# One layer of a neighbourhood-attention, gated-recurrence and sparse-expert block: modulation vectors as the stationary operand between the steps of the first normalization, row constants through DRAM, the output weight scaled during the recurrence, the router's steps spread over later tiles

## The chip, the cores and the metric

The program runs on the 8 cores of one Trainium2 chip. Each core handles two of the 16 batch elements by itself and no core waits for another. The metric is the device time of the slowest core in microseconds (us), as the median of several executions.

## The reference, cut to what matters

```python
mod = silu(c) @ w_mod + b_mod                      # 1024 x 6144 weight, one vector per batch element
sh_a, sc_a, ga_a, sh_f, sc_f, ga_f = split(mod, 6) # and the same for the context vector c_ctx
h  = rms(x, norm_mix) * (1 + sc_a) + sh_a          # x: 2048 tokens x 1024, ctx: 256 tokens x 1024
hc = rms(ctx, norm_mix) * (1 + csc_a) + csh_a
na_q, na_k, na_v, hg_q, hg_i, hg_ff, hg_fb, hg_g = split(h @ w_in)
na_out = neighbourhood_attention(na_q, na_k, na_v, hc)       # 8 heads of 64
hg_out = two_way_gated_recurrence(hg_*, hc) * silu(hg_g)     # 4 heads of 128
x = x + ga_a * (concat(na_out, hg_out) @ w_out)
h = rms(x, norm_ffn) * (1 + sc_f) + sh_f
gate = router(h @ w_grp + b_grp, h @ w_exp + b_exp)          # 4 groups of 4 experts, top 2 in one group
x = x + ga_f * sum_e gate[:, e] * (silu(h @ w1[e]) * (h @ w3[e])) @ w2[e]
out = rms(x, norm_final)
```

## The kernel before, in words

Every engine runs its own hand-written instruction list; the order in the code is the order on the engine, and semaphores carry each dependence. SyncE (SP) issues most DMAs, in the order of its own list. The stages of a core are:

- **p0**, once: constants are loaded, then `w_mod` comes in 12 pieces of 2 MB into two buffers `wst`. TensorE multiplies each piece as the stationary operand (blocks of 128x128, float32) by the three vectors `scT`, 32 matmuls of 3 columns per piece, and VectorE adds the bias into `modT`. From it come `A_a` and `A_f`, the scales of the two normalizations.
- For each of the two batch elements: **p1** loads 18 tiles of 128 tokens (16 of `x`, 2 of `ctx`) into four buffers `xst`; ScalarE squares and sums, VectorE builds a diagonal matrix `Dm` of the reciprocal norm, TensorE multiplies the eight blocks of a tile by it (which transposes and scales at once), and ScalarE or VectorE applies scale and shift in eight pieces of 128x128 (`hT`, `hcT`).
- **na**: 18 value projections (the first TensorE work of the stage, with the weight `wv`), stores of `vst` to DRAM and loads back as windows, then 64 steps of attention.
- **hg**: four heads of the recurrence in slots, `g` = 0 to 4 with 16 slots `s` each; at `g` = 4 no projection is left, only the backward chain of head 3 and its outputs. In slots 6 and 13 of `g` < 4 a 3 MB piece of expert weight is cast from DRAM to DRAM (`cast`).
- **pc**: `rep_dve` and `rep_pe` spread three rows (`gaA`, `Af`, `Bf`) over the partitions by a diagonal and a matmul with ones; the router's constant `crep` is built; `w_out` is loaded (`wo32`) and scaled into `wo` by eight VectorE instructions; then 16 tiles of output projection (`proj`), residual add `x1`, square and norm, transposes of `x1`, `t32` and, on GpSimd, the row `hx`. After each fourth tile the router runs: TensorE's logits (`LT`), their transpose (`L4`), VectorE's chain `route`, TensorE's ranks, the rest of `route`, and GpSimd's scatters of the rows to DRAM.
- Then the dispatch (`disp`), 81 expert blocks (**moe**, which starts with `rep_pe` and `rep_dve` of `gaF`), and the last sum and norm (**fin**).

`enter(E, stage)` makes an engine wait until all four compute engines have passed a stage; `claim` makes TensorE wait for the reader of a PSUM bank.

Of the kernel before, what the change touches and what calls it, by code (L numbers as in the profile page):

```python
# [127 lines left out]
def program(known, NB=2):  # L128
# [3 lines left out]
    with ExitStack() as es:  # L132
# [28 lines left out]
        hs_d = nc.dram_tensor("h_sorted", [16 * CAP, ROW], I32).ap()  # L161
        x1_d = nc.dram_tensor("x_mixed", [NB, SEQ, D], F32).ap()
# [5 lines left out]
        PE, ACT, DVE, POOL = sem("pe_done"), sem("act_done"), sem("dve_done"), sem("pool_done")  # L168
        CONST, ID16 = sem("const_loaded", 16), sem("ident16_loaded", 16)
        WMOD = [sem("wmod_loaded%d" % i, 16) for i in range(2)]  # L170
        XST = [sem("x_loaded%d" % i, 16) for i in range(4)]
# [8 lines left out]
        WO, GA = sem("wo_loaded", 16), sem("rows_loaded", 16)  # L180
        X1S = [sem("x1_stored%d" % i, 16) for i in range(3)]
# [50 lines left out]
        A = Arena(nc, "p0", base)  # L232
        wst = [A.take("wst%d" % i, [128, 8, 512], F32) for i in range(2)]

        A = Arena(nc, "p1", base)
        xst = [A.take("xst%d" % i, [128, D], F32) for i in range(4)]
        junk1 = A.take("junk1", [128, D], BF16)
        Dm1 = [A.take("Dm1_%d" % i, [128, 128], F32) for i in range(3)]
# [8 lines left out]
        wv = A.take("wv", [128, 8, 512], BF16)  # L247
        Vw = A.take("Vw", [128, 4, 8, 520], BF16)
# [4 lines left out]
        krot = A.take("krot", [128, 4, 1024], BF16)  # L253
        bias = [A.take("bias%d" % i, [128, 24 * 128], F32) for i in range(2)]
# [17 lines left out]
        sgt = [A.take("sgt%d" % i, [128, NT, 128], BF16) for i in range(2)]  # L272
        vt = [A.take("vt%d" % i, [128, NT, 128], BF16) for i in range(2)]
        vct = A.take("vct", [128, 2, 128], BF16)
# [4 lines left out]
        qe = [[A.take("qe%d%d" % (i, d), [128, SEQ], BF16) for d in range(2)] for i in range(2)]  # L279
        ke = [[A.take("ke%d%d" % (i, d), [128, SEQ], BF16) for d in range(2)] for i in range(2)]  # L280
        ee = [A.take("ee%d" % d, [128, 2, 16], F32) for d in range(2)]
        gin = [[A.take("gin%d%d" % (i, d), [128, 16], F32) for d in range(2)] for i in range(2)]
        cL = A.take("cL", [128, LC], F32)
        cB = A.take("cB", [128, LC + 16], F32)
        ckd = A.take("ckd", [128, 2, LC], BF16)
        cend = A.take("cend", [128, 1], F32)
# [17 lines left out]
        Dg = [A.take("Dg%d" % i, [128, 128], F32) for i in range(2)]  # L304
        xin = [A.take("xin%d" % i, [128, D], F32) for i in range(3)]
        x1 = [A.take("x1_%d" % i, [128, D], F32) for i in range(3)]
# [3 lines left out]
        wrp = A.take("wrp", [128, 8, 20], F32)  # L310
        crep = A.take("crep", [128, 20], F32)
# [18 lines left out]
        DgF = [A.take("DgF%d" % i, [128, 128], F32) for i in range(2)]  # L330
# [40 lines left out]
        def p0_sp(sp):  # L371
            for dst, src in ((ident32, ident_d), (tri, tri_d), (bmodT, bmodT_d), (nmixT, nmixT_d), (nffnT, nffnT_d),
                             (lbraw, lbT_d), (hgn, hgn_d), (scT, cT_d), (consts, idx_d)):
# [3 lines left out]
            for j in range(12):  # L377
                if j >= 2:
                    sp.wait_ge(*when(PE, "mod", j - 2))
                sp.e.dma_start(out=wst[j % 2][:], in_=wmod_d[:, j * 512:(j + 1) * 512].rearrange("(k p) n -> p k n", p=128)).then_inc(*done(WMOD[j % 2], j))  # L380

# [14 lines left out]
        def p0_pe(pe):  # L396
            pe.wait_ge(*when(ACT, "scT"))
            for j in range(12):
# [1648 lines left out]
```

## Time and profile before

| | us |
|---|---|
| median of 3 runs (lowest, highest) | 2708.87 (2696.57, 2735.01) |
| the profiled execution, its own time | 2724.07 |
| its span on core 3, the slowest | 2722.5 |
| its spans on the cores | 2660.3 to 2722.5 |

The profile is of core 3. Share of its span in which an engine was busy: TensorE 67%, VectorE 48%, ScalarE 36%, GpSimd 38%. The trace starts at the first instruction of the core; stage borders are read from it as times since then. In the first 182 us TensorE is in p0, at 254.7 us and 1100.8 us it begins na, at 871.7 us and 1708.1 us the output projection, at 1918 us the first expert block.

### The profile page before, as it was taken

Reading aid. Unit: us, or ns where it says so; the run is one execution under the profiler, and the core shown is the slowest. Engines: PE = TensorE matmul, PEld = TensorE weight load, DVE = VectorE, ACT = ScalarE, POOL = GpSimd, SP = SyncE. Lnnn points to the kernel's source line nnn. Section 1 sums busy time; section 2 is a strip of 40 time slices with the busy share of each in tenths; the row PEclk is TensorE's granted clock in tenths of the full one; section 3 lists DMA queues with packets and bytes.
Section 4 is the critical chain, followed back from the end, with each engine's and each line's share of the span. In section 5 each row is a group of like instructions: output and inputs, shape, how many; then the busy total and the mean of one; then the engine's idle time right before and its main releaser. Section 6 shows DMA issues by size and latency. Waiting matters only on the chain.

```text
span 2722.5 us, 49745 instructions; the slowest of 8 cores (2660.3 to 2722.5 us)
## 1 busy us (share of the span) xinstructions
PE 1822.5 (67%) x17376; PEld 1302.9 (48%) x17376; DVE 1310.1 (48%) x3197; ACT 982.9 (36%) x1918; POOL 1046.2 (38%) x1155
## 2 busy tenths in 40 slices
PE   7977766766755765767777665772788888887000
PEld 7975344545443325344445454331666666665000
DVE  0003477466575444277456665554333333333656
ACT  0007366555551326356556661330111111111222
POOL 0000455255450441265255551243244444442454
PEclk9999898878776887999877885885899999999555
DMA  6656532286863547632187654445465454434998
GB/s 159 151 128 198 124 108 77 32 105 91 113 94 109 163 132 195 173 106 83 42 111 103 94 86 124 135 152 185 174 232 173 164 183 152 168 116 155 306 332 307
DMA packets 109446, 396.89 MB, mean 146 GB/s; under 512 B 25357, under 2 KB 37901, under 8 KB 97936
## 3 DMA queue, kind: packets, MB, share of 16 engines
q0 software_dynamic: 44208, 191.24, 30.8%
q1 hardware_dynamic: 64992, 202.47, 23.7%
q8 instruction: 142, 2.33, 0.4%
q14 instruction: 104, 0.85, 0.1%
HBM read 575.19 MB, written 147.52 MB: 265 GB/s over the span
## 4 chain that ended last, share of the span: by engine, by line
PE 44%; DVE 14%; issue 11%; ACT 10%; DMA 10%; another core or an unknown queue 6%; POOL 2%; SPq 1%; DVEq 1%; ACTq 0%; POOLq 0%
PE ps L877 6%; PE ps L404 6%; PE ps L1430 5%; DMA yf<-y_pairs 4%; PE ps L1765 4%; PE ps L1780 3%; PE ps L888 3%; PE ps L1771 3%; PE ps L596 3%; DMA wx<-wexp_bf,widx 2%; PE ps L1445 2%; PE ps L607 1%; DVE sh L761 1%; DMA xst<-x 1%
## 5 line engine op out<-in xcount | busy, mean ns | idle before, releaser
L1791 ACT ACTIVATE sa<-ps 128x512 f32<-128x512 f32 x81 | 48.4, 598 | 487.3 <-PE ps L1771 251.9
L877 PE MATMUL ps<-hT,hgw 128*128 128x512 bf16 x768 | 207.0, 423 | 2.0 <-ACT mixT L738 2.0
L1827 DVE TENSOR_TENSOR uT<-sa,ps 128x256 bf16<-128x256 f32 x162 | 62.6, 419 | 295.4 <-ACT sa L1791 238.5
L1771 PE MATMUL ps<-hTb,wx 128*128 128x128 bf16 x2592 | 174.4, 220 | 41.9 <-issue 40.8
L1722 POOL DMA_INDIRECT y_pairs<-ysb,yidx x81 | 81.6, 1008 | 292.3 <-DVE hTb L1810 124.9
L1771 PEld LDWEIGHTS ps<-hTb,wx 128*128 128x128 bf16 x2592 | 151.2, 98 | 55.5 <-issue 55.2
L1780 PE MATMUL ps<-wx,uT 128*128 128x512 bf16 x648 | 154.9, 381 | 33.9 <-DVE uT L1827 28.7
L404 PE MATMUL ps<-scT,wst 128*128 128x3 f32 x768 | 164.0, 353 | 18.1 <-DMA wst<-w_mod 18.1
L1630 POOL TENSOR_TENSOR hx<-t,Bf 128x1024 bf16<-128x1024 f32 x32 | 75.1, 2352 | 258.7 <-ACT junk L1471 134.4
L1765 PEld LDWEIGHTS ps<-hTb,wx 128*128 128x128 bf16 x2592 | 156.6, 100 | 33.8 <-issue 17.5
L404 PEld LDWEIGHTS ps<-scT,wst 128*128 128x128 f32 x768 | 163.9, 333 | 18.0 <-issue 18.0
L1765 PE MATMUL ps<-hTb,wx 128*128 128x128 bf16 x2592 | 163.8, 223 | 12.1 <-DMA wx<-wexp_bf,widx 9.0
L1312 DVE SCALAR_TENSOR_TENSOR Ws<-Ws,gin,ps 128x128 f32<-128x128 f32 x240 | 83.5, 348 | 174.0 <-PE ps L1115 106.2
L596 PE MATMUL ps<-hT,wqk 128*128 128x512 bf16 x512 | 138.1, 405 | 42.8 <-DVE rec L832 40.5
L710 ACT ACTIVATE Pt<-S 128x384 bf16<-128x384 f32 (+1 forms) x256 | 139.0, 582 | 66.7 <-DVE S L819 65.6
L766 POOL TENSOR_TENSOR sh<-sh,ropeS_s 128x512 f32<-128x512 f32 x64 | 81.4, 1271 | 203.0 <-DVE rec L832 120.8
L819 DVE SCALAR_TENSOR_TENSOR S<-ps,bias 128x384 f32<-128x384 f32 (+1 forms) x256 | 146.9, 616 | 3.7 <-PE ps L641 2.5
L1430 PE MATMUL ps<-wo,mixT 128*128 128x512 bf16 x512 | 132.7, 420 | 19.7 <-DVE wo L1516 19.7
L888 PE MATMUL ps<-hgw,hT 128*128 128x128 bf16 x2048 | 137.0, 230 | 7.7 <-issue 7.3
L1901 POOL TENSOR_TENSOR xf<-xf,ysum 128x1024 f32<-128x1024 f32 x32 | 102.1, 3190 | 103.9 <-DVE ysum L1888 103.9
L888 PEld LDWEIGHTS ps<-hgw,hT 128*128 128x128 bf16 x2048 | 128.7, 104 | 8.4 <-issue 8.3
L993 POOL TENSOR_TENSOR dm<-Bx 128x512 f32<-128x512 f32 x64 | 68.5, 1070 | 150.5 <-DVE Bx L970 150.5
(260 smaller groups left out, 4174.9 us busy)
## 6 DMA issues: line engine op xcount, KB each, us to landing
wexp_bf<-w_exp POOLq DMA_DIRECT2D x16, 3072.0 KB, 28.6
yf<-y_pairs SPq DMA_DIRECT2D x32, 1024.0 KB, 13.7
wst<-w_mod SPq DMA_DIRECT2D x12, 2048.0 KB, 10.7
bias<-biasg SPq DMA_DIRECT2D x16, 1152.0 KB, 5.3
xst<-x SPq DMA_DIRECT2D x32, 512.0 KB
xin<-x SPq DMA_DIRECT2D x32, 512.0 KB
x_mixed<-x SPq DMA_DIRECT2D x32, 512.0 KB
xf<-x_mixed SPq DMA_DIRECT2D x32, 512.0 KB, 10.3
```

The source lines that it names most:

```text
L404: i = pe.e.matmul(pb[:, cc * 8:cc * 8 + 3], wst[j % 2][:, k, cc * 128:(cc + 1) * 128], scT[:, k, :], start=k == 0, stop=k == 7)
L596: i = pe.e.matmul(pb, w[:, k, c0:c0 + 128], hT[:, k, tile * 512:(tile + 1) * 512], start=k == 0, stop=k == 7)
L710: act.e.activation(Pt[hh][:, s % 4, 0:nl * 128], S32[(2 * s + hh) % 4][:, 0:nl * 128], AF.Exp).then_inc(*done(ACT, "exps", b, j, s, hh))
L819: dve.e.scalar_tensor_tensor(S32[u % 4][:, 0:nl * 128], bank(2 * (s % 2) + hh)[:, 0:nl * 128], 0.125, bias[n % 2][:, at:at + nl * 128], AL ...
L877: o = pe.e.matmul(pb, w[:, k, :], hT[:, k, t512(i)], start=k == 0, stop=k == 7)
L888: o = pe.e.matmul(pb[:, ti * 128:(ti + 1) * 128], lhs, w[:, k, :], start=k == 0, stop=k == 7)
L1312: dve.e.scalar_tensor_tensor(Ws[dr][(i + 1) % 4][:], Ws[dr][i % 4][:], gin[h % 2][dr][:, c:c + 1], bank(3)[:, (c % 4) * 128:(c % 4 + 1) * ...
L1430: o = pe.e.matmul(pb[:, nh * 512:(nh + 1) * 512], mixT[:, kc, i * 128:(i + 1) * 128], wo[:, kc, nh * 512:(nh + 1) * 512], start=kc == 0, s ...
L1765: o = pe.e.matmul(bank(t % 2)[:, fc * 128:(fc + 1) * 128], w[:, k * 512 + fc * 128:k * 512 + (fc + 1) * 128], h[:, k, :], start=k == 0, st ...
L1771: o = pe.e.matmul(bank(2 + hf)[:, (fc % 2) * 128:(fc % 2 + 1) * 128], w[:, 4096 + k * 512 + fc * 128:4096 + k * 512 + (fc + 1) * 128], h[: ...
L1780: o = pe.e.matmul(bank(6 + nh), uT[t % 2][:, kc, :], w[:, 8192 + kc * 1024 + nh * 512:8192 + kc * 1024 + (nh + 1) * 512], start=kc == 0, s ...
L1901: pool.e.tensor_tensor(xf[i % 3][:], xf[i % 3][:], ysum[i % 2][:], ALU.add).then_inc(*done(POOL, "x2", i))
```

## The change

Seven things, all shown in the diff or the rows below it:

1. The modulation is computed with the vectors `scT` (3 columns) stationary and `w_mod` moving, 8 matmuls of 512 columns per piece, followed by a copy (`mrow`) and four small transposes. There are three `wst` buffers, in another place in memory. The pieces 0 to 9 are worked on between the chunks of p1 of the first batch element, 10 and 11 in that of the second.
2. p1 has eight `xst` buffers and goes by chunks of four tiles. VectorE scales the tile in place, TensorE transposes it, and each of 8 blocks of a chunk is evicted in one instruction of 512 columns, ScalarE and VectorE in turn.
3. The row constants are transposed once, stored to a DRAM tensor `mod_rows`, and later loaded to all partitions by a DMA each (`row`). `rep_dve` and `rep_pe` are gone, for `gaF` as well.
4. `gaA` and `wo32` are loaded once `last_gates` is passed, which is about the start of `g` = 4. VectorE scales blocks 4 to 7 of `wo` in slots 6, 8, 10 and 11, GpSimd blocks 0 to 3 in slots 6, 8, 10 and 12.
5. The router's constant is computed by 8 matmuls in slot 6 of `g` = 4.
6. In pc the logits, the transposes by token, `route`, the new function `place` (the second part of the old `route`) and the ranks stand at different tiles of the loop, up to three tiles after the one they stood at.
7. SyncE waits for the stores of `mod_rows` before it stores the first `vst`.

```diff
+        def mod_pe(pe, j):
+            pe.wait_ge(*when(WMOD[j % 3], j))
+            claim(pe, [6 + j % 2], (DVE, ("modT", j)))
+            for k in range(8):
+                i = pe.e.matmul(bank(6 + j % 2)[0:3, :], scT[:, k, :], wst[j % 3][:, k, :], start=k == 0, stop=k == 7)
+            i.then_inc(*done(PE, "mod", j))
+        def mod_turn(pe, j):
+            pe.wait_ge(*when(ACT, "mrow", j))
+            for cc in range(4):
+                i = pe.e.transpose(bank(6 + j % 2)[:, cc * 8:cc * 8 + 3], mrow[j % 2][:, cc * 128:(cc + 1) * 128], ident32[0:3, 0:3])
...
+        def p1_turn(pe, b, c):
+            for k in range(8):
+                key = p1_key(b, c, k)
+                claim(pe, [key], (DVE if k % 2 else ACT, ("p1h", b, c, k)))
+                for i in four(c):
+                    pe.wait_ge(*when(DVE, "p1x", b, i))
+                    o = pe.e.transpose(bank(key)[:, (i % 4) * 128:(i % 4 + 1) * 128], xst[i % 8][:, k * 128:(k + 1) * 128], ident32[:])
...
         def p1_act(act, b):
...
+            for i in four(0):
+                p1_square(act, b, i)
+            if b == 0:
+                mod_keep(act, 0)
+            for i in four(1):
+                p1_square(act, b, i)
...
+            for c in range(5):
+                p1_keep_act(act, b, c)
...
+            rows_store(sp, b)
+            sp.wait_ge(*when(ROWS, b, 1))
...
+        def last_gates(E, b):
+
+            E.wait_ge(*when(DVE, "qe", b, 3, 1, 3))
+            E.wait_ge(*when(ACT, "gin", b, 3, 1))
+            E.wait_ge(*when(PE, "s0", b, 3, 1))
+            E.wait_ge(*when(DVE, "ohn", b, 2, 0))
...
+            if s in (6, 8, 10, 11):
+                wo_scale(dve, DVE, b, {6: 4, 8: 5, 10: 6, 11: 7}[s])
...
+        def wo_scale(E, by, b, k):
+            last_gates(E, b)
+            E.wait_ge(*when(WO, b))
+            E.wait_ge(*when(GA, b, "a"))
...
         def pc_sp(sp, b):
-            enter(sp, ("hg", b))
+            last_gates(sp, b)
+            sp.wait_ge(*when(ROWS, 0, 1))
+            sp.e.dma_start(out=gaA[:], in_=row(b, 0)).then_inc(*done(GA, b, "a"))
             sp.e.dma_start(out=wo32[:], in_=wout_d.rearrange("(k p) n -> p k n", p=128)).then_inc(*done(WO, b))
...
+                if i - 2 < NT and i % 4 == 1 and i > 2:
+                    logits(pe, b, (i - 2) // 4)
+                if i - 3 < NT and i % 4 == 2 and i > 3:
+                    by_token(pe, b, (i - 3) // 4)
+                if i - 6 >= 0 and i % 4 == 1 and i > 6:
+                    rank(pe, b, (i - 6) // 4)
```

SyncE's queue in the first stage, before: the last two pieces of `w_mod`, then the first tiles of p1 (`xst`).

```order
L380 DMA wst_73<-w_mod 128x8x512
L380 DMA wst_74<-w_mod 128x8x512
L447 DMA xst_75<-x 128x1024
L447 DMA xst_76<-x 128x1024
L447 DMA xst_77<-x 128x1024
```

And now, from the last of the first eight tiles on:

```order
L506 DMA xst_81<-x 128x1024
L392 DMA wst_94<-w_mod 128x8x512
L392 DMA wst_95<-w_mod 128x8x512
L506 DMA xst_74<-x 128x1024
L506 DMA xst_75<-x 128x1024
L506 DMA xst_76<-x 128x1024
L506 DMA xst_77<-x 128x1024
L392 DMA wst_96<-w_mod 128x8x512
L392 DMA wst_94<-w_mod 128x8x512
L506 DMA xst_78<-x 128x1024
```

The tiles of x now stand between the pieces of `w_mod`; pieces 3 and 4 follow tile 7, pieces 5 and 6 follow tile 11.

VectorE in `g` = 4 of the recurrence, before, slots 6 and 7 (`hss` is the sum of squares, `ohn` the normed output of a quarter):

```order
L1325 TENSOR_TENSOR At_175<-ps,tri 64x2x64 x2
L1333 TENSOR_REDUCE hss_182<-hsqb 128x4
L1342 SCALAR_TENSOR_TENSOR ohn_180<-ps,hss_182,sgt_131 128x128 x4
L1333 TENSOR_REDUCE hss_181<-hsqb 128x4
L1342 SCALAR_TENSOR_TENSOR ohn_179<-ps,hss_181,sgt_131 128x128 x4
```

And now:

```order
L1572 COPY shf<-modT 128x1024
L1573 TENSOR_TENSOR wrp<-wr_63,A_f 128x160
L1509 TENSOR_REDUCE hss_187<-hsqb 128x4
L1587 SCALAR_TENSOR_TENSOR wo<-wo_190,hgn,gaA 128x1024
L1518 SCALAR_TENSOR_TENSOR ohn_185<-ps,hss_187,sgt_156 128x128 x4
L1509 TENSOR_REDUCE hss_186<-hsqb 128x4
L1518 SCALAR_TENSOR_TENSOR ohn_184<-ps,hss_186,sgt_156 128x128 x4
```

The first scaling of `wo`, which waits for the loads of `wo32` and `gaA`, stands between the first sum and the first normed output.

TensorE in pc at the first router group, before (L1430 projection, L1437 transposes of `x1`, L1445 logits, L1450 transposes by token, L1456 to L1460 ranks):

```order
L1437 MATMUL ps<-ident_45,x_1_197 128x128 x8
L1445 MATMUL ps<-x1T_186,wrp 20x512 x8
L1450 MATMUL ps<-ident_45,LT 128x20 x4
L1456 MATMUL ps<-M_221,tri_69 128x16 x2
L1458 MATMUL ps<-M_221,one_70 128x16
L1456 MATMUL ps<-M_221,tri_69 128x16
L1458 MATMUL ps<-M_221,one_70 128x16 x2
L1456 MATMUL ps<-M_221,tri_69 128x16
L1458 MATMUL ps<-M_221,one_70 128x16 x3
L1460 MATMUL ps<-M_221,one_70 128x16 x4
L1430 MATMUL ps<-wo,mixT 128x512 x16
```

And now (L1622 projection, L1629, L1644, L1650, L1658 likewise):

```order
L1644 MATMUL ps<-x1T_191,wrp 20x512 x8
L1622 MATMUL ps<-wo,mixT 128x512 x16
L1629 MATMUL ps<-ident_45,x_2_204 128x128 x8
L1650 MATMUL ps<-ident_45,LT 128x20 x4
L1622 MATMUL ps<-wo,mixT 128x512 x16
L1629 MATMUL ps<-ident_45,x_0_202 128x128 x8
L1622 MATMUL ps<-wo,mixT 128x512 x16
L1629 MATMUL ps<-ident_45,x_1_203 128x128 x8
L1622 MATMUL ps<-wo,mixT 128x512 x16
L1629 MATMUL ps<-ident_45,x_2_204 128x128 x8
L1644 MATMUL ps<-x1T_192,wrp 20x512 x8
L1658 MATMUL ps<-M_225,tri_69 128x16 x2
```

Between the logits and the transposes by token there is now one tile's projection, and between these and the ranks there are three tiles and the next group's logits.

## Rows read from the trace of the kernel before

**Rows 1.** Chain of work, first 300 us: start, length, what

```profile
18.06 163.98 PE ps L404 x768
...
254.72 15.40 PE ps L607 x64
```

**Rows 2.** Chain of work, 760 to 880 us: first recurrence's end

```profile
834.32 0.61 ACT mixT L1245
...
871.74 8.44 PE ps L1430 x30
```

**Rows 3.** TensorE in time, first router group of the first pc

```profile
898.72 7.04 PE L1445 MATMUL ps<-x1T,wrp 128*20 128x512 f32 x16
...
913.59 0.20 PE L1456 MATMUL ps<-M,tri 128*128 128x16 bf16 x2 [6.61 <-DVE rt L1589]
...
913.97 6.48 PE L1430 MATMUL ps<-wo,mixT 128*128 128x512 bf16 x16
920.28 1.04 PE L1437 MATMUL ps<-ident,x 128*128 128x128 f32 x8
921.16 3.62 PE L1430 MATMUL ps<-wo,mixT 128*128 128x512 bf16 x16
```

**Rows 4.** Chain of work, 1630 us on: second recurrence's end, pc, moe

```profile
1670.67 0.61 ACT mixT L1245
...
1708.07 8.84 PE ps L1430 x32
...
1836.57 1.08 PE ps L1437 x8
...
1896.08 19.89 DMA hrow<-h_sorted,hidx
```

**Rows 5.** Stretches: length, busy of five engines, granted clock, DMA share, GB/s

```profile
12.00:17.00 5.00, 0.00 (x0) 0.00 (x0) 0.00 (x0) 2.27 (x4) 0.00 (x0) 1.00 0.99 301
120.00:182.00 62.00, 62.00 (x291) 61.94 (x291) 2.42 (x16) 0.00 (x0) 0.00 (x0) 1.00 0.45 120
1033.00:1038.00 5.00, 1.35 (x6) 1.38 (x7) 1.02 (x4) 3.98 (x7) 3.84 (x4) 0.50 1.03 312
...
800.00:820.00 20.00, 10.26 (x88) 8.22 (x88) 11.16 (x34) 4.69 (x10) 10.05 (x18) 0.56 0.70 106
840.00:845.00 5.00, 3.63 (x15) 2.83 (x13) 2.23 (x7) 0.00 (x0) 0.00 (x0) 0.50 0.99 331
930.00:946.00 16.00, 11.67 (x44) 4.14 (x42) 5.22 (x13) 6.05 (x14) 12.70 (x10) 0.93 0.99 278
```

**Rows 6.** DMA issues: count, size written, median us to landing

```profile
wexp_bf<-w_exp POOLq DMA_DIRECT2D x16, 3072.0 KB, 28.6
...
wst<-w_mod SPq DMA_DIRECT2D x12, 2048.0 KB, 10.7
...
wo<-w_out SPq DMA_DIRECT2D x2, 4096.0 KB, 15.9
...
nfrep<-nfin_row SPq DMA_DIRECT2D x1, 512.0 KB, 5.7
```

**Rows 7.** SyncE in time: the first loads of the second p1

```profile
1027.85 45.73 SPq L447 DMA_DIRECT2D xst<-x  x14
```

**Rows 8.** Chain of work from 1000 us: value projections of the second na

```profile
1100.80 15.61 PE ps L607 x64
```

**Rows 9.** ScalarE, VectorE, GpSimd in time, singly, around 800 and 1000 us

```profile
800.76 0.22 ACT L1015 ACTIVATE gin<-gin 128x16 f32<-128x16 f32 x1 [0.93 <-POOL gin L1011]
...
816.54 0.69 DVE L1333 TENSOR_REDUCE hss<-hsqb 128x4 f32<-128x512 f32 x1
...
1000.41 2.65 DVE L1537 SCALAR_TENSOR_TENSOR t<-x,rstd,Af 128x1024 f32<-128x1024 f32 x1 [0.98 <-ACT rstd L1475]
...
999.63 2.35 POOL L1630 TENSOR_TENSOR hx<-t,Bf 128x1024 bf16<-128x1024 f32 x1 [1.72 <-DVE t L1537]
```

**Rows 10.** One line's instructions: `wo` scaling on VectorE, min/median/max ns

```profile
L1516 DVE SCALAR_TENSOR_TENSOR wo<-wo,hgn,gaA x8: 1279/1280/1280, 866.7 to 1706.6; 128x1024 bf16<-128x1024 f32 x8
```

More of the change, by code:

```diff
@@ new lines, in p1_dve @@
+            if b:
+                enter(dve, before(b))
+            for i in range(8):
+                p1_scale(dve, b, i)
+            if b == 0:
+                for j in range(4):
+                    mod_dve(dve, j)
+                dve.wait_ge(*when(DVE, "modT", 3))
+                for n in range(3):
+                    dve.e.scalar_tensor_tensor(A_a[:, :, n], modT[:, 8:16, n], 1.0, nmixT[:], ALU.add, ALU.mult).then_inc(*done(DVE))
+                V.here(DVE, "A_a")
+            for c in range(5):
+                p1_keep_dve(dve, b, c)
+                for i in four(c + 2) if c < 3 else ():
+                    p1_scale(dve, b, i)
+                if b == 0 and c:
+                    mod_dve(dve, 3 + c)
+                if b and c in (2, 3):
+                    mod_dve(dve, 8 + c)
@@ L487, in p1_dve @@
+            if b == 0:
+                mod_dve(dve, 8)
+                mod_dve(dve, 9)
+                dve.wait_ge(*when(DVE, "modT", 9))
+                dve.wait_ge(*when(CONST, "all"))
+                for n in range(NB):
+                    dve.e.scalar_tensor_tensor(A_f[:, :, n], modT[:, 32:40, n], 1.0, nffnT[:], ALU.add, ALU.mult).then_inc(*done(DVE))
+                V.here(DVE, "A_f")
+            rows_dve(dve, b)
             V.here(DVE, "end", ("p1", b))
         def p1_pe(pe, b):
-            enter(pe, before(b))
@@ L491, in p1_pe @@
[L491 to L497 removed]
+            if b:
+                enter(pe, before(b))
@@ L1462, in pc_pe, with logits @@
-            V.here(PE, "end", ("pc", b))
+                if i - 2 < NT and i % 4 == 1 and i > 2:
[4 more added lines that the diff above has]
+                    rank(pe, b, (i - 6) // 4)
+            V.here(PE, "end", ("pc", b))
+        def logits(pe, b, q):
+            pe.wait_ge(*when(ACT, "x1T", b, 4 * q + 3))
+            pe.wait_ge(*when(DVE, "wrp", b))
+            claim(pe, [6], (ACT, ("LT", b, q)))
+            for k in range(8):
+                o = pe.e.matmul(bank(6)[0:20, :], wrp[:, k, :], x1T[q % 2][:, k, :], start=k == 0, stop=k == 7)
+            o.then_inc(*done(PE, "LT", b, q))
@@ L1841, in fin_sp @@
             stored(sp, NB - 1)
-            sp.e.dma_start(out=nfrep[:], in_=nfin_d.partition_broadcast(128)).then_inc(*done(NFIN, "all"))
+            sp.e.dma_start(out=nfrep[:], in_=nfin_d.partition_broadcast(128)).then_inc(*done(NFIN))
+            for b in range(NB):
+                sp.e.dma_start(out=gaF[b][:], in_=row(b, 3)).then_inc(*done(NFIN, "all" if b else "first"))
             for i in range(3):
```

434 lines of the change are left out of this document (263 added, 171 removed).

## The prediction

> **What bounds the kernel now.** I read the chain of work first, because the busy shares (TensorE 67%, no other over half) say that no engine is full over the whole span. Up to the first value projection the chain is one long piece of TensorE: 164 us of modulation matmuls of 3 columns, then p1, and na starts at 254.7 us [rows 1]. Between the end of each recurrence and the first output projection lies a stretch without any of the big work: 834.3 + 0.6 to 871.7 and 1670.7 + 0.6 to 1708.1, so 36.8 us each time [rows 2, 4]. In it `rep_dve` and `rep_pe` hand 24 diagonals to and fro, and the eight scalings of `wo` follow. Third, TensorE's own rows in pc: logits end at 905.8, the next projection starts at 914.0, and 6.6 us of that is waiting for VectorE's `route`; that projection then takes 6.48 us instead of 3.62 [rows 3]. This happens after the first three of four groups of each element. The stages between (na, hg up to `g` = 4) and the last third (moe, fin) are not touched, except at their borders. I work the sum out against the profiled execution (2724.1 us, span 2722.5) and take the 15 us to the median off at the end.
>
> **Front of the first element (na starts at 254.7 now).** Two paths. *Transfers:* ten pieces of w_mod are 21.0 MB, 18 tiles of x and ctx 9.4 MB. While several loads are queued the core's DMA moves 301 to 331 GB/s with a busy share near 1, against 120 GB/s in the modulation stage, where one load at a time waits for TensorE [rows 5]. So 30.4 MB at 320 is 95 us. wv and the first two wqk are cast on the way by GpSimd's queue: 2.1 MB written; the nearest cast row is 3.1 MB in 28.6 us [rows 6], so 20 us more. With 4 us for start and constants that is 119 us if never idle. It will be idle: tiles 8 to 11 wait for the transposes of chunk 0, which stand behind piece 3 on TensorE, and piece 3 was queued behind tile 7. I count 14 us of such holes: 133 us. After the last piece come its 8 matmuls, four transposes, `A_f` and the row transposes, 7 + 5 us: 145 us. *TensorE:* the nearest row to the new matmul is the router's, which also moves 512 float32 columns over a narrow stationary: 8 take 7.04 us (16 records, two for each) [rows 3]. Piece 3 lands at about 62 us (6.3 MB + 4.2 MB + 2.1 MB at 320, and the cast, and 4); after it come pieces 3 to 9, 7 x 7.04 = 49 us, 144 transposes at 1.04/8 [rows 3] = 19 us, and some 9 us in which a chunk waits for its evictions: 139 us. The two are so close that they will not overlap cleanly; waits also lower the clock, as after the router's wait. I take 150 us, a gain of 105. Bounds: 135 us (gain 120), and 200 us (gain 55) if all seven pieces run at twice 7.04 and the transposes too. Nothing hides if this fails, it is all ahead of na.
>
> **Front of the second element.** Now 1027.85 to 1100.8, 73 us [rows 7, 8]. Here the change adds work: pieces 10 and 11, 4.2 MB, stand in SyncE's queue ahead of tiles 12 to 17, and on TensorE in front of chunks 2 and 3. Transfers: (9.4 + 4.2) MB at 320 = 43 us, the eight last scatters (2.1 MB, 312 GB/s beside the first loads [rows 5]) 7, the casts 20, start 2, and about 4 idle, since ScalarE now squares all of tiles 0 to 7 ahead of its first eviction. That is 76, and behind the last tile 5 us of transposes, evictions and rows: 81, a loss of 8 (0 to 18; the upper end with slow matmuls).
>
> **From the recurrence to pc.** All `rep` work and the scalings leave the 36.8 us; the scalings, 4 x 1.28 [rows 10], and `shf` and `wrp` (about 1.3 by the same 1024 columns) go into `g` = 4 on VectorE. What is late next is wo32. `last_gates` opens when `gin` is done, at 801.0 [rows 9]; the 4.2 MB took 15.9 us when nothing else ran [rows 6], so 817.4 at the earliest. But a cast is in flight then: from 800 to 820 the DMA is busy 0.70 of the time at 106 GB/s [rows 5], 14 us of its time. Behind that wo32 comes at 830. I take 826, nearer to this end as the cast's queue is already filled. VectorE reaches its first scaling when the sum ends at 817.2 [rows 9] and stands there for 9 us; behind it queue both normed outputs, on which TensorE's transposes, and the masks for the last four chunks, on which its outputs wait. So the recurrence ends 9 + 5.1 + 1.3 = 15.4 us later, less 1 us of waits absorbed, and a projection follows at once: gain 36.8 - 14.4 = 22. GpSimd's four scalings (2.35 each by its 1024-column row [rows 9]) end by 836 and are hidden as long as wo32 comes before 840. In one place VectorE's `t32` took 2.65 instead of 1.28 while GpSimd's add ran [rows 9]; if all four scalings suffer so, 5.5 us more. Bounds of the gain: 12 to 30. Twice: 44.
>
> The Trainium skill (GPSIMD Engine Reference, section Specifications) says that GpSimd's way to SBUF is shared with VectorE and contends with VectorE instructions in a two-port mode or with two SBUF inputs. The long `t32` agrees. By that rule only the scalings would be hit, not the sums and normed outputs, and the sum would move by some 2 us an element. The skill (DMA: Bandwidth & Descriptors, section Queues, rings and completion order) also says that each DMA engine takes packets from the queues in turn, which speaks against loading wo32 beside a cast: by it both finish near the sum of their times, the 830 of the upper bound, and the gain is 18.
>
> **pc.** Now 128.5 us from the first projection to the last tile's transposes [rows 4]. With no wait for `route`: 16 tiles of about 4.4 (0.88 between the starts of transposes and projection, then 3.5) = 70, three logits of 7.04 = 21, three small groups 2.4, slow first tiles 2: 95.8 us. On VectorE `route` is some 6 us long and stands behind tile 4q+6; TensorE has two PSUM pairs, so 8 us pass until it needs the sum of the next tile: hidden. `place` waits for the ranks, which stand behind the next group's logits, and ends about when the projection after them does: hidden too. The cover is thin on the DMA side: an element's tiles in, x1 out and scattered rows out are 25 MB, which at the 278 GB/s of a stretch with scatters [rows 5] are 91 us, nearly the whole stage. I add 5 us for that, and 2 in the tail, where `place` of group 2 now stands ahead of `route` of group 3. Gain 128.5 - 95.8 - 7 = 26, bounds 10 and 32. Twice: 52.
>
> **The rest.** gaF's matmuls lay beside the wait for the first gathered rows, 19.9 us [rows 4]: no gain, and two broadcast loads more in that stretch, +2 (0 to 6). SyncE's wait for the stored rows, with the vst stores and windows queued behind it and ScalarE's vst buffers behind those: +1 per element (0 to 3).
>
> Sum: -105 + 8 - 44 - 52 + 2 + 2 = -189. 2724 - 189 = 2535, less 15: **2520 us**.
>
> **The rivals.**
> 1. *The front runs at the lower clock.* The holes between pieces keep TensorE at 1.2 GHz; the projection after the router's wait (6.48 for 3.62) speaks for it, the granted clock of 1.00 through the modulation stage [rows 5] against it, though that stage had no holes. na starts at 200 or later: 2520 + 50 = 2570, and a few more in the second element: 2575.
> 2. *The DMA becomes the bound of pc and of the second front.* 278 GB/s with scatters against 331 without speaks for it. pc gains 20 instead of 52 and the second front loses 18: 2562.
> 3. *Both:* 2617.
> 4. *The loads still go one at a time.* SyncE's list is one queue, and each buffer's wait blocks what stands behind it, so the rate stays near 130 GB/s. The eight tiles and three pieces ahead of the first wait speak against it. The front then takes 235 us and the second 105: 2520 + 85 + 24 = 2629. This is also the case in which the change does not do what it says.
> 5. *The broadcast rows are slow, and the kernel is slower than before.* A `row` load reads one 4 KB line 128 times; gaA stands ahead of wo32, Af and Bf ahead of the first residual add, six loads on the path. It decides when a load costs over 32 us (189/6); at 45 us each the time is 2760. The load of the same form, nfrep, landed in 5.7 us [rows 6].
>
> **How the numbers follow.** Chances: my forecast 0.66, rivals 0.13, 0.12, 0.03, 0.05, 0.01. My own case reaches from 2475 (all terms near their good ends) to about 2560; the range must take in rivals 1 and 2 with their own spread: **2475 to 2600**, which leaves out rivals 3, 4 and 5 and the tails. A measurement of this kernel can tell about 2% (54 us) from no change. Faster by more than that means below 2655: all but rival 5 and the tail of 4: 0.97, within 2% 0.02, slower 0.01.
>
> **What the changed profile would show.** The first value projection at 150 us, with DMA near 300 GB/s through most of what is ahead; at 200 and a clock of half, rival 1. The second na 81 us after the first load of its p1, with holes in front of chunks 2 and 3. In `g` = 4 a VectorE wait of 9 us on wo's load and the first projection at once after the last ohn's transposes. In pc no wait of TensorE for VectorE's `route`, and 103 us from first projection to last transposes; waits of `x1` on xin or on stores mean rival 2. I would be wrong if the wide float32 matmuls with 3 stationary columns cost much more than the router's, or if chunk evictions hold TensorE more than 9 us in all.

## The result, and the profile after

The changed kernel takes 2593.89 us (median of 4 runs, 2588.86 to 2612.96) against 2721.94 us for the kernel before in the same comparison; the ratio is 0.957, with a 95% interval from 0.947 to 0.968. It is faster by 128 us, where I had forecast 189. The direction was right and the range (2475 to 2600) holds the time, but the point was 74 us too low. The profiled execution took 2588.86 us, its span is 2587.2 us on core 1.

Three of the runs below have a wide spread, since one die ran at a lower clock in some of their executions; they stand without a ratio, and their stretches are read from cores that were not touched by it. For numbers 5, 7 and 8 the comparison with the kernel before counts as unclear although their intervals lie below 1: in it the kernel before ran from 2693.78 to 2862.17 us. For these the stretches say more than the whole time.

Both kernels were later profiled once more on one and the same chip (labels c1_before and c2_after below). There the starts of the same instructions, averaged over the eight cores, give this table. "Gates" is the start of the last `gin` exponential, "transposes" the last `x1` transpose of an element.

| stretch | before | after | difference | my term |
|---|---|---|---|---|
| start to first value projection | 254.7 | 158.0 | -96.7 | -105 |
| to the gates of element 0 | 550.6 | 541.6 | -9.0 | +1 |
| to the first output projection | 70.9 | 61.2 | -9.8 | -22 |
| to the last transposes | 128.7 | 119.8 | -8.9 | -26 |
| to the second value projection | 97.7 | 116.3 | +18.7 | +8 |
| to the gates of element 1 | 540.5 | 540.5 | 0.0 | +1 |
| to the first output projection | 71.0 | 58.3 | -12.7 | -22 |
| to the last transposes | 129.1 | 120.1 | -9.0 | -26 |
| to the first expert block | 81.3 | 86.0 | +4.8 | +2 |
| experts | 547.7 | 541.0 | -6.6 | 0 |
| last sum and norm | 220.4 | 219.9 | -0.5 | 0 |
| sum | 2692.6 | 2562.7 | -129.8 | -189 |

The projection stage is short of its term by 34 us, the way to it by 21.5, the second front by 10.7 (9.7 with the +1 counted there), the first front by 8.3, the dispatch by 2.8. Some 18 us came for nothing that I had forecast.

**The front**, the chain of waits of core 1 from the start to the first value projection, which answers to [rows 1]; columns are start, length, what:

```profile
10.33 5.22 SPq L385
15.59 15.18 SPq L385
...
43.97 13.52 DMA xst<-x
...
60.97 9.79 PE ps L451 x16
...
71.96 7.04 PE ps L451 x16
...
120.08 9.22 PE ps L451 x16
...
160.63 4.42 PE ps L779 x10
```

A piece of the modulation costs 7.04 us, to the hundredth what the router's row had said [rows 3], but 9.3 to 9.8 us in stretches whose granted clock was 0.71 to 0.75. The chain begins on SyncE: behind three loads of 2 MB each (and one small one), the issue of a 4 KB constant took 15.18 us, and the first tile of x was issued only at 38.8. What a late tile does to TensorE shows in its own instructions (L451 is the matmuls of a piece, L463 the transposes of a piece before; in brackets the idle time ahead and what ended it):

```profile
34.44 9.40 PE L451 MATMUL ps<-wst,scT 128*3 128x512 f32 x16 [10.19 <-DMA wst<-w_mod]
53.17 0.56 PE L463 MATMUL ps<-ident,mrow 3*128 3x3 f32 x4 [9.32 <-ACT mrow L458]
60.97 9.79 PE L451 MATMUL ps<-wst,scT 128*3 128x512 f32 x16 [7.25 <-DVE modT L470]
71.96 7.03 PE L451 MATMUL ps<-wst,scT 128*3 128x512 f32 x16 [0.86 <-DVE modT L470]
```

and in VectorE's ahead of the one at 60.97:

```profile
59.55 0.75 DVE L548 TENSOR_SCALAR xst<-xst,rstd 128x1024 f32<-128x1024 f32 x1 [0.17 <-DVE rstd L545]
60.22 0.60 DVE L470 TENSOR_SCALAR modT<-ps,bmodT 128x3 f32<-128x3 f32 x4
```

The three matmul groups are those of pieces 1, 2 and 3. Piece 2 had landed at 40.8 us. Ahead of it TensorE transposes piece 0, whose copy `mrow` stands in ScalarE's list behind the squares of four tiles of x. Then its matmuls need the PSUM bank of piece 0, which VectorE empties (`modT`) only when it has scaled all eight tiles of x, and the last of them landed at 57.5. So TensorE stood through most of the time from 43.8 to 61.0, and piece 3, landed at 63.7, began at 71.96.

The second hole is in the busy time of the engines in stretches of 10 us (granted clock, DMA share and rate at the end):

```profile
60.00:70.00 10.00, 9.03 (x15) 1.58 (x16) 0.82 (x5) 0.00 (x0) 0.00 (x0) 0.67 0.82 287
70.00:80.00 10.00, 8.65 (x30) 2.17 (x28) 1.17 (x8) 1.17 (x2) 0.00 (x0) 1.00 0.00 0
80.00:90.00 10.00, 10.00 (x51) 4.87 (x50) 4.11 (x12) 3.93 (x6) 0.00 (x0) 1.00 0.40 113
```

At 0 GB/s SyncE stands at the wait for chunk 0's transposes, with the next piece of `w_mod` queued behind that wait.

**From the gates to the projection**, the chain of core 1, which answers to the stretch of [rows 2] and [rows 4]:

```profile
703.88 0.22 ACT gin L1187
...
704.59 34.59 DMA wo<-w_out
...
739.70 0.06 DVE wo L1587
...
742.83 1.13 DVE ohn L1518 x4
...
761.21 4.00 PE ps L1622 x9
```

and VectorE's instructions there, with the idle time ahead of one in brackets:

```profile
720.47 0.68 DVE L1509 TENSOR_REDUCE hss<-hsqb 128x4 f32<-128x512 f32 x1
739.70 3.11 DVE L1587 SCALAR_TENSOR_TENSOR wo<-wo,hgn,gaA 128x1024 bf16<-128x1024 f32 x1 [18.55 <-DMA wo<-w_out]
742.83 1.13 DVE L1518 SCALAR_TENSOR_TENSOR ohn<-ps,hss,sgt 128x128 bf16<-128x128 f32 x4
```

The wait of VectorE that I had put at 9 us is 18.6, and 21.7 in the second element. The projection does follow the recurrence at once.

**In the projection stage** the wait for `route` of [rows 3] is gone, and another has come. The instructions of core 1 around the first one, from the time line:

```profile
804.11 1.04 PE L1629 MATMUL ps<-ident,x 128*128 128x128 f32 x8
804.98 3.62 PE L1622 MATMUL ps<-wo,mixT 128*128 128x512 bf16 x16
808.66 0.23 DVE L1777 TENSOR_TENSOR M<-M,M 128x64 bf16<-128x64 f32 x1
808.91 1.29 DVE L1716 TENSOR_TENSOR x<-ps,xin 128x512 f32<-128x512 f32 x2
810.29 1.06 ACT L1672 ACTIVATE junk<-x 128x1024 bf16<-128x1024 f32 x1 [7.11 <-DVE x L1716]
812.03 1.06 ACT L1684 ACTIVATE x1T<-ps 128x512 f32<-128x512 f32 x2
813.24 1.94 PE L1629 MATMUL ps<-ident,x 128*128 128x128 f32 x8 [4.64 <-ACT rt L1697]
814.97 4.87 PE L1622 MATMUL ps<-wo,mixT 128*128 128x512 bf16 x16
```

Read it backwards. TensorE's transposes at 813.24 need their PSUM pair, of which there is one; the transposes of 804.11 lie in it until ScalarE evicts them at 812.03. That eviction stands in ScalarE's list behind the square of the next tile, the square waits for the sum, and the sum waits behind VectorE's routing, 7.5 us from 801.40 to 808.89. (The profile books the wait under `rt` L1697, the instruction behind that eviction in ScalarE's list; the two end 0.1 us apart.) TensorE was ready at 808.6, so it stands for 4.6 us, and then 1.94 and 4.87 us are paid for work that takes 1.04 and 3.62.

### The profile page after: what moved, and what is told of

Its sections match the earlier page's. It is cut to its first block, busy times and chain, and to the rows that moved or that the text cites. A ratio compares the mean times of both kernels' runs of the same rounds, so it can differ in the third digit from the quotient of the medians.

```text
span 2587.2 us, 47474 instructions; the slowest of 8 cores (2490.0 to 2587.2 us)
## 1 busy us (share of the span) xinstructions
PE 1680.5 (65%) x16438; PEld 1093.8 (42%) x16438; DVE 1299.7 (50%) x2982; ACT 962.7 (37%) x1826; POOL 1065.7 (41%) x1163
## 4 chain that ended last, share of the span: by engine, by line
PE 42%; DMA 17%; DVE 15%; issue 11%; ACT 8%; POOL 3%; SPq 3%; another core or an unknown queue 1%; DVEq 1%; ACTq 0%; POOLq 0%
PE ps L1049 6%; DMA yf<-y_pairs 5%; PE ps L1964 5%; PE ps L1970 4%; PE ps L1979 4%; DMA wx<-wexp_bf,widx 4%; PE ps L1060 3%; PE ps L1622 3%; DMA wo<-w_out 3%; DMA xst<-x 3%; PE ps L768 3%; PE ps L451 2%; PE ps L1644 2%; PE ps L779 2%; DVE sh L933 1%
## 5 line engine op out<-in xcount | busy, mean ns | idle before, releaser
L1964 PE MATMUL ps<-hTb,wx 128*128 128x128 bf16 x2592 | 165.8, 224 | 22.7 <-DMA wx<-wexp_bf,widx 18.6
L1964 PEld LDWEIGHTS ps<-hTb,wx 128*128 128x128 bf16 x2592 | 158.0, 101 | 45.4 <-issue 30.1
L938 POOL TENSOR_TENSOR sh<-sh,ropeS_s 128x512 f32<-128x512 f32 x64 | 81.4, 1272 | 204.7 <-DVE rec L1004 120.8
L1970 PEld LDWEIGHTS ps<-hTb,wx 128*128 128x128 bf16 x2592 | 153.5, 100 | 15.1 <-issue 13.7
L1622 PE MATMUL ps<-wo,mixT 128*128 128x512 bf16 x512 | 126.4, 405 | 1.9 <-ACT mixT L1419 1.9
L451 PE MATMUL ps<-wst,scT 128*3 128x512 f32 x192 | 99.8, 681 | 38.2 <-DMA wst<-w_mod 30.1
L1552 POOL TENSOR_SCALAR Tf<-Ws,gin 128x128 bf16<-128x128 f32 x128 | 75.3, 603 | 112.2 <-DVE Ws L1488 75.3
## 6 DMA issues: line engine op xcount, KB each, us to landing
wexp_bf<-w_exp POOLq DMA_DIRECT2D x16, 3072.0 KB, 30.6
```

The lines of the kernel that those rows point to most:

```text
L451: i = pe.e.matmul(bank(6 + j % 2)[0:3, :], scT[:, k, :], wst[j % 3][:, k, :], start=k == 0, stop=k == 7)
L1622: o = pe.e.matmul(pb[:, nh * 512:(nh + 1) * 512], mixT[:, kc, i * 128:(i + 1) * 128], wo[:, kc, nh * 512:(nh + 1) * 512], start=kc == 0, s ...
L1964: o = pe.e.matmul(bank(t % 2)[:, fc * 128:(fc + 1) * 128], w[:, k * 512 + fc * 128:k * 512 + (fc + 1) * 128], h[:, k, :], start=k == 0, st ...
L1970: o = pe.e.matmul(bank(2 + hf)[:, (fc % 2) * 128:(fc % 2 + 1) * 128], w[:, 4096 + k * 512 + fc * 128:4096 + k * 512 + (fc + 1) * 128], h[: ...
```

## The experiments

Runs of e1 to e4 are on one chip, e5 to e8 on another, the last three on a third.

**1. The eviction ahead of the square (e1_evict_first).**

```diff
 def pc_act(act, b):
     for i in range(NT + 4):
+        # evict x1T of tile i - 1
         # square of tile i, its norm
-        # evict x1T of tile i - 1
```

> The changed kernel, but in the output-projection stage ScalarE evicts the transposes of tile i-1 (x1T) before it squares tile i, instead of after. Theory: three times per element TensorE's transposes wait because their one PSUM pair is freed by an eviction that stands behind the next square in ScalarE's list, and that square waits for a sum that stands behind VectorE's 7.5 us of routing; the stall is 4.6 us (9.1 at the last), and the work behind it runs slow, in all about 6 us of the 120. Expected: from the first projection to the last transposes 102 to 107 us instead of 120 in both elements, wait of the transposes for ScalarE gone, time 25 to 36 us less than the changed kernel's (about 2563). Rival (the transfers bound this stage): the transposes then wait for the sums and the sums for xin or x1 stores, 117 to 120 us as now, no change of time.

Measured: projection stage 111.6 and 112.8 us on core 1, 110.0 and 110.1 on core 0, with 120.5 and 120.0, 118.3 and 118.7 in the changed kernel. The waits of TensorE there, first of the changed kernel, then of this one (total, times, longest):

```profile
PE ps L1629 <- ACT rt L1697: 18.6, 3, 9.1
```

```profile
PE ps L1629 <- DVE x L1716: 14.8, 4, 8.2
```

The wait for ScalarE is gone and the stage is 7 to 9 us shorter, but 3 to 6 us over the 107 at which my expectation ended: now the transposes wait for the sum itself, which still stands behind the routing, 8.2 us at the last tile. No wait of VectorE for xin has come up, so the rival is out. The median of its 4 runs (2640.05, 2599.77 to 2870.38) has no ratio.

**2. The last cast later (e2_cast_later).**

```diff
-if g < 4 and s in (6, 13):
+if g < 4 and s in (6, 13) and (g, s) != (3, 13):
     cast(pool, 8 * b + 2 * g + (s == 13))
 if g == 4 and s in (6, 8, 10, 12):
     wo_scale(pool, POOL, b, s // 2 - 3)
+    if s == 12: cast(pool, 8 * b + 7)
```

> The changed kernel, but the last of the eight expert-weight casts of each element is issued by GpSimd behind its last scaling of the output weight instead of in slot 13 of the last head. Theory A (the cast in flight stretches the load of the output weight): the load lands 20 to 25 us after its issue instead of 34.6 and 38.6, VectorE's wait in the recurrence falls from 18.6 and 21.7 to 6 to 10 us, gates to first projection from 57 and 61 us to 45 to 50, some 20 us in all less, unless the cast then slows the projection stage's loads. Theory B (the rows and the first tiles of x, 2.6 MB queued right behind the load, stretch it): 32 us or more, as now.

Measured: 2571.97 us, ratio 0.935 (0.923 to 0.946). Gates to projection 43.1 and 39.7 us on core 1, less than the 45 to 50 expected. The loads between 690 and 745 us (KB each, us to landing), first of the changed kernel, then of this one:

```profile
wo<-w_out SPq DMA_DIRECT2D x1, 4096.0 KB, 34.6
wexp_bf<-w_exp POOLq DMA_DIRECT2D x1, 3072.0 KB, 30.6
gaA<-mod_rows SPq DMA_DIRECT2D x1, 512.0 KB, 23.0
```

```profile
wo<-w_out SPq DMA_DIRECT2D x1, 4096.0 KB, 20.3
gaA<-mod_rows SPq DMA_DIRECT2D x1, 512.0 KB, 6.3
```

Theory A holds (in the second element the load took 16.8 us). What the load gained the cast takes back in part from the next stage, which grew to 128.7 and 123.1 us; VectorE's sums have a wait that was not there:

```profile
DVE x L1718 <- DMA xin<-x: 10.2, 1, 10.2
```

**3. The other loads held back (e3_loads_behind_wo).**

```diff
     sp.e.dma_start(out=wo32[:], in_=...).then_inc(*done(WO, b))
+    sp.wait_ge(*when(WO, b))
     for i in range(NT):
```

> The changed kernel, but SyncE holds the first three tiles of x and the rows Af and Bf until the output weight has landed. Theory B (these 2.6 MB stretch its load): it lands after 26 to 29 us instead of 34.6 and 38.6, VectorE's wait falls by some 8 us each, but the first sum may wait for its tile. Theory A (only the cast does): 34 us or more as now, and the first sums later by up to 5 us.

Measured: 2613.44 us, ratio 0.950 (0.936 to 0.964); gates to projection 58.7 and 61.7 us. The output weight landed after 35.9 us, with nothing queued behind it:

```profile
wo<-w_out SPq DMA_DIRECT2D x1, 4096.0 KB, 35.9
wexp_bf<-w_exp POOLq DMA_DIRECT2D x1, 3072.0 KB, 28.7
Af<-mod_rows SPq DMA_DIRECT2D x1, 512.0 KB, 6.1
```

Theory B is out: loads queued later on the same queue don't delay an earlier one, a cast on the other queue does.

**4. VectorE's scalings at the end (e4_scale_at_end).**

```diff
-if s in (6, 8, 10, 11):
-    wo_scale(dve, DVE, b, {6: 4, 8: 5, 10: 6, 11: 7}[s])
+if s == 15:
+    for k in range(4, 8): wo_scale(dve, DVE, b, k)
```

> The changed kernel, but VectorE's four scalings of the output weight stand together at the end of the recurrence (slot 15) instead of in slots 6, 8, 10 and 11; GpSimd's stay. Theory: the loss is VectorE standing at its first scaling with the normed outputs and masks queued behind it, not the transfer as such. Gates to end of recurrence were 33.5 us before the change, the load takes 35 to 38 us, then GpSimd's four scalings 10 us: first projection 46 to 50 us after the gates instead of 57 and 61, VectorE's wait 1 to 5 us, 20 us in all less than the changed kernel. Rival: the recurrence is held by something else as well (GpSimd or TensorE at a low clock) and the projection starts where it does now, or later by the 5 us of scalings.

Measured: gates to projection 49.8 and 47.9 us on core 1, 47.2 and 42.9 on core 0. The chain of core 1:

```profile
701.74 35.39 DMA wo<-w_out
...
740.67 9.93 DVE wo L1588 x3
750.84 9.33 PE ps L1623 x32
```

So moving VectorE's scalings out of the recurrence gave 7.5 us of core 1's 57.3, and 13 of the second element's 61.3, although the load took 35.4 and 33.6 us, about as long as before; what an early load gives on top is in number 7. Three scalings took 9.93 us, 3.3 each, with GpSimd's four beside them. The median of its 4 runs is 2631.18 (2571.5 to 2694.64), too wide for a verdict.

**5. The front's queue (e5_front_order).**

```diff
 for j in range(3): mod_load(sp, j)
-# tri, nffnT, hgn, consts, wr32, brrep
 for i in range(8): x_load(sp, b, i)
 mod_load(sp, 3); mod_load(sp, 4)
+mod_load(sp, 5)
+# tri, nffnT, hgn, consts, wr32, brrep
 for i in four(2): x_load(sp, b, i)
-mod_load(sp, 5)
 mod_load(sp, 6)
```

> The changed kernel with SyncE's queue in another order in the front: the six small constants that nobody needs there stand behind the first eight tiles of x and pieces 3 to 5 instead of ahead of them, and piece 5 stands ahead of tiles 8 to 11. Theory: the front misses its 150 us by two holes, x tiles issued at 38.8 to 44.5 us because the small loads ahead of them took up to 15 us each to issue, and 14 us with an idle DMA (70 to 84 us) while SyncE waits for chunk 0's transposes with piece 5 queued behind the wait. Expected: tiles of x issued by 33 us, the idle stretch under 7 us, first value projection at 148 to 154 us instead of 154 to 160.6 on the same core. Rival: the front is bound by TensorE, whose wide matmuls with three stationary columns took 99.8 us for 12 pieces, 8.3 each, and the first projection stays within 3 us of 160.

Measured: 2619.15 us, ratio 0.968 (0.960 to 0.977), no sign of a gain in the whole; but the first value projection came at 146.7, 153.0 and 149.8 us on cores 0, 1 and 6. On core 6 the tiles of x were issued from 10.14 us on (all eight by 35.6), and the idle stretch is filled:

```profile
10.14 25.46 SPq L502 DMA_DIRECT2D xst<-x  x8
```

```profile
60.00:70.00 10.00, 9.14 (x22) 1.85 (x21) 0.61 (x4) 0.59 (x1) 0.00 (x0) 0.88 0.42 134
70.00:80.00 10.00, 9.51 (x53) 5.06 (x52) 3.99 (x15) 3.15 (x5) 0.00 (x0) 1.00 0.81 229
```

Over the eight cores the first value projection came at 149.2 us, against 157.4 and 156.9 in numbers 6 and 7, which ran on the same chip with the old order: the order of one queue was the 8 us that the front missed. About 4 of them are there before piece 2: its matmuls begin at 57.02 on core 6 here and at 60.86 in number 7. The run changes two things at once (the constants, and piece 5 ahead of the wait) and doesn't part them further. In the whole the gain can't be told apart with two runs: cores 6 and 7 spent 130.2 and 130.8 us between the last transposes and the second value projection, the other six 108.8 to 113.8, and I don't know why.

**6. The router back in its place (e6_old_router).**

```diff
-if i - 2 < NT and i % 4 == 1 and i > 2: logits(...)
-if i - 3 < NT and i % 4 == 2 and i > 3: by_token(...)
-if i - 6 >= 0 and i % 4 == 1 and i > 6: rank(...)
+t = i - 2
+if t >= 0 and t % 4 == 3: logits(...); by_token(...); rank(...)
 # route and place on VectorE at t = i - 2, scatters at i - 3
```

> The changed kernel with the router's steps (logits, transposes by token, routing, ranks, scatters) back at the tiles of the loop at which they stood before. It tells what the delay of the router gave at all. My sum had 26 us for the whole stage per element. Theory: the wait that it took away (6.6 us of TensorE three times) came back as the 4.6 us wait for the eviction, so the delay gave only the difference: first projection to last transposes 126 to 131 us instead of 120, time 12 to 22 us more than the changed kernel. Rival: the stage is bound by something that the router's place does not touch, 120 us as now, or shorter.

Measured: projection stage 128.6 and 128.2 us on core 0. TensorE's waits there:

```profile
PE ps L1657 <- DVE M L1772: 22.2, 3, 7.7
```

The same core of the changed kernel (second profile) has 120.2 and 119.6. So moving the router gave 8.5 us an element, not 26. And it cost: averaged over cores 0 to 3, the stretches behind it were 109.1 and 78.8 us here, 114.4 and 85.5 there. Over both elements the delay gave 17 us and took back 12. So the 12 to 22 us that I expected on the whole time don't show in the stretches; these come from two chips, and the median, 2675.97 (2598.06 to 2686.64), has no ratio.

**7. The casts five slots earlier (e7_casts_early).**

```diff
-if g < 4 and s in (6, 13):
-    cast(pool, 8 * b + 2 * g + (s == 13))
+if g < 4 and s in (1, 8):
+    cast(pool, 8 * b + 2 * g + (s == 8))
```

> The changed kernel with the eight expert-weight casts of an element five slots earlier (slots 1 and 8 of each head instead of 6 and 13), so that the last lands before the gates open. With the last cast behind the scalings the load of the output weight fell from 35 to 19 us but the projection stage grew by 3 to 8 us, its x tiles landing late beside the cast. Theory: here both are free: gates to first projection 40 to 44 us instead of 57 and 61, projection stage 120, 25 to 35 us in all less than the changed kernel. Rival: the earlier casts hold up the loads of the heads' weights on the same queue and the recurrence itself gets longer by as much.

Measured: 2559.48 us, ratio 0.946 (0.938 to 0.955). Gates to projection 39.6 and 40.9 us on core 6 (the table's stretch is 61.2 and 58.3), projection stage 120.3 and 120.8. The rival is out: from the first value projection to the gates it is 544.0 and 537.0 us in the mean of the cores, with 541.6 and 540.5 in the table. The load:

```profile
wo<-w_out SPq DMA_DIRECT2D x1, 4096.0 KB, 16.5
gaA<-mod_rows SPq DMA_DIRECT2D x1, 512.0 KB, 5.2
```

16.5 us is what the load took alone before the change [rows 6], and 40 is close to the 70.7 - 22 - 9 = 40 us that my sum gives with no wait of VectorE.

**8. Four edits together (e8_combined):** numbers 1, 5 and 7, and `route` cut in two.

```diff
 # VectorE, tile i
 t = i - 3
 if 0 <= t < NT and t % 4 == 3: route(dve, b, t // 4)    # up to rt_d
+t = i - 4
+if 0 <= t < NT and t % 4 == 3: route2(dve, b, t // 4)   # the rest
```

> Four edits together on the changed kernel: x1T evicted ahead of the next square, casts in slots 1 and 8, the front's queue order, and VectorE's routing cut in two, its second part behind the next tile's sum (so a sum waits behind some 4 us at a time instead of 7.5). Expected by my reading: front 150, gates to projection 42, projection stage 103 to 107 us instead of 120 with no wait of the transposes over 1 us, sum 2587 - 8 - 2 x 17 - 2 x 15 = 2515 or so on the chip of the changed kernel's profile; ratio to the kernel before 0.92 to 0.935. Rival: with the stalls gone the transfers or the clock take over and less than half of it is seen.

Measured: 2513.18 us (2509.99 to 2558.89), ratio 0.932 (0.925 to 0.939), the fastest median of all. It is faster than the kernel before; the changed kernel did not run beside it, but the two intervals (0.925 to 0.939, and 0.947 to 0.968 for the changed kernel) don't meet. Averages over the eight cores: front 148.5, gates to projection 39.7 and 40.3, projection stage 104.5 and 105.1, all as expected. One part missed: I had expected no wait of the transposes over 1 us, and on core 7 TensorE still waits for the sums up to 3.1 us:

```profile
PE ps L1629 <- DVE x L1716: 7.0, 3, 3.1
```

No run has the cut of `route` alone; the stage is 6 to 7 us shorter than with number 1's edit alone (111 us).

**9. Both kernels on one chip (c1_before, c2_after).**

> The kernel before once more, for a second profile beside one of the changed kernel on the same chip. The two profiles so far differ by 21 us in the expert stage on their slowest cores (585.4 and 564.5), which the change does not touch. If that is a difference between cores and chips, the expert stages of the two kernels here agree within 10 us core by core; if the changed kernel really gives the experts 20 us, it shows again.

> The changed kernel once more, on the chip of the run before. Stages as in its first profile: front 154 to 161 us, gates to projection 54 to 62, projection stage 118 to 121; the expert stage within 10 us of the kernel before on the same core.

The table at the top is from these two. The expert stage did not agree within 10 us on each core: the differences are +0.6, +5.4, -13.5, -20.9, -23.9, -19.1, +9.2 and +9.0 us, of both signs, 6.6 less in the mean. Cores differ far more among themselves (509 to 591 us before), so the 21 us between the first two profiles can be such scatter. Whether any of it belongs to the change is open. Of the other stretches of the changed kernel the front (153.9 to 160.9) and the projection stage (118.9 to 121.4) are as expected; gates to projection is wider, 50.4 to 64.1 us instead of 54 to 62.

**10. The ranks one tile earlier (e9_tail):** `rank` and `place` at tile 4q+8 instead of 4q+9.

> The four edits together, and the ranks and the second part of the router one tile earlier. Behind the last tile of an element the second part of group 2 stood ahead of the routing of group 3 (3.5 us), and the stretch from the last transposes to the first expert block grew from 80.7 to 88.5 us, that to the second value projection from 98.4 to 112.6 with 8 expected. Theory: both stretches some 3 us shorter than with the four edits alone, time 5 to 8 us less or not to be told apart. Rival: the earlier place makes the sums of that tile wait, projection stage 106 or more instead of 104, no gain.

Measured: 2525.74 us, ratio 0.930 (0.927 to 0.933), not to be told from number 8. The rival holds: the stage is 110.5 and 108.5 us in the mean of the cores. On core 0 the stage takes 108.8 and 107.5 us, TensorE now waits for the masks of the routing, and the stretches behind it (115.0, 86.6) are no shorter than in number 8 (111.4, 83.1).

```profile
PE ps L1658 <- DVE M L1792: 15.4, 3, 6.2
```

## Why the prediction was right in direction and 60 us off in size

- **What bounds the kernel** was read rightly: the three places named are the ones that got shorter, and the stages between them changed by 9 us at most.
- **Front, -105; measured -97.** The price of the matmul (7.04 us) and the count of idle DMA time (14 us; the trace has 70 to 84) were right, and piece 3 landed at 63.7, near the 62 forecast. The step that failed is the next, "after it come pieces 3 to 9": it takes TensorE for free when piece 3 lands. TensorE was in piece 2 until 70.8, since the bank that piece 2 needs is emptied behind the scaling of eight tiles of x, and these came late: I treated an issue as free, while small constants ahead of the tiles took up to 15 us each to issue. So piece 3 began 8 us after it landed. Two of the seven pieces counted there also ran at a lower clock (9.79 and 9.29 us), 5 us more and a part of rival 1. TensorE's path, forecast at 139, ended at 156. Number 5 gives back 8 us.
- **Second front, +8; measured +19.** From the first load to the value projection it is 73.6 before and 86.9 after on the common chip (13 instead of 8; the bound was 18), and the tail in front of it grew by 5, from 24.0 to 29.4 us between last transposes and first load. The transfers took what I had given them: on core 0 of c2_after the last tile landed 75.9 us after the first load, with 76 forecast. The step that failed is "behind the last tile 5 us of transposes, evictions and rows". That tile landed at 979.5, and TensorE, in its order, was still two steps behind:

```profile
973.02 8.36 PE L451 MATMUL ps<-wst,scT 128*3 128x512 f32 x16
981.30 3.71 PE L559 MATMUL ps<-ident,xst 128*128 128x128 f32 x32
985.28 2.18 PE L559 MATMUL ps<-ident,xst 128*128 128x128 f32 x16
```

  Piece 11's matmuls and the transposes of chunks 3 and 4 end at 987.5, and the value projection starts at 989.1, 9.6 us behind the last tile. The longer tail goes with the router's delay: with the router back in its place (number 6) it is 24.8 us. No run tests the first of the two by itself.
- **From the recurrence to the projection, -44; measured -22.5.** The step that failed is "I take 826, nearer to this end as the cast's queue is already filled". The cast was issued at 694.9, the output weight at 704.6, and it landed at 739.2, so 35 us after the gates, where I had 25. Numbers 2, 3 and 7 show that it is the cast that does it. The bound 830 was too low as well, since I gave the cast only its 14 us of the past window, not the whole rest of its transfer.
- **pc, -52; measured -18.** The step that failed is "TensorE has two PSUM pairs, so 8 us pass until it needs the sum of the next tile: hidden". That holds for the projection; the transposes have one pair, freed by an instruction two places behind the routing on another engine. Numbers 1 and 6 show it from both sides, number 8 brings the stage to 104.5 and 105.1, near the 103 forecast. The routing also takes 7.5 us instead of 6.
- **Rivals.** The front at the lower clock (rival 1, and 3 with it) is out as a whole: na starts at 158 us, not 200. DMA as the bound (rival 2) is out for the projection stage: VectorE's sums have no wait for xin or stores in the changed kernel; where one came, in number 2, a cast had been put there. Its time, 2562, was nearer to the truth than mine, but for a reason that is not so; its 18 us for the second front are what was measured (18.7), yet the transfers there took what I had forecast. Loads one at a time (4) are out, with the core's DMA at 287 GB/s from 60 to 70 us, and so are slow rows (5): `gaA` lands in 5.2 us without a cast beside it and 23.0 with one.
- **Not forecast:** 9 us less from the first value projection to the gates of element 0, and 6.6 in the experts. Both are open. Before the change that stretch was 10 us longer in element 0 than in element 1 (550.6 and 540.5), and it no longer is (541.6 and 540.5).

The Trainium skill (DMA: Bandwidth & Descriptors, section Queues, rings and completion order) says that each DMA engine takes packets from its queues in turn. I had read from that rule that both transfers end near the sum of their times, which is 28.6 + 15.9 = 44.5 us by [rows 6]. The trace agrees for the load: from the cast's issue to the landing of `wo32` it is 739.2 - 694.9 = 44.3 (35.8 to 50.6 over the cores and elements of both profiles). It does not agree for the cast, which landed 30.6 us after its issue, at 725.5, hardly later than the 28.6 of [rows 6]. From 704.6 to 725.5, while both were under way, the core's DMA moved 99 to 158 GB/s, and after that 228 to 415 GB/s until the load landed 13.7 us later. So the two did not share evenly: the cast went on as before, and the load got through mostly behind it.

## What to carry to other kernels

When work is put behind a wait, follow the wait through every in-order list: which instruction on the next engine stands behind the delayed one, and which single buffer does that instruction free. Here it happened twice, to the bank of piece 0 in the front and to the transposes' pair in the projection stage. Count a transfer that meets another queue's at the sum of both, and where one has slack move that one, not the needed one. In a queue of DMAs an issue is free only while nothing large is queued ahead.

## What the runs showed of the hardware that I had not expected

- The issue of a small load (4 KB) behind three 2 MB loads held SyncE for 15.18 us; early in the program such issues take 0.4.
- 4 MB beside a cast land in 34.6 us, without it in 16.5 to 20.3; a broadcast row of 512 KB in 23.0 and 5.2.
- VectorE's scaling of 1024 columns took 3.11 us with GpSimd's scaling beside it (median of the eight 1.8, shortest 1.27), and a 16-column subtraction of the router 1.55 us instead of 0.18 while GpSimd's add ran:

```profile
801.62 2.35 POOL L1833 TENSOR_TENSOR hx<-t,Bf 128x1024 bf16<-128x1024 f32 x1 [9.06 <-DVE L L1747]
802.45 1.55 DVE L1752 TENSOR_TENSOR rt<-L,rt 128x16 f32<-128x16 f32 x1
804.10 0.18 DVE L1753 TENSOR_TENSOR rt<-L,rt 128x16 f32<-128x16 f32 x1
```

  The Trainium skill (GPSIMD Engine Reference, section Specifications) says that GpSimd shares its way to SBUF with VectorE and contends with VectorE instructions that have two SBUF inputs. These rows agree: the slow ones have two, and the normed outputs (`ohn`), which read one input from PSUM, took 1.13 us beside GpSimd's scalings and 1.12 behind them.
- The expert stage of one program takes 509 us on one core and 591 on another of the same chip, with the same number of blocks.
